# Two function tables, one for logarithms and one for exponentials, in place of one for both, in the mixer of a hybrid encoder

**Profile.** The page is one execution under the profiler, slowest core; times in us unless marked ns, Lnnn a source line. Parts: engine busy times, 40 slices in busy tenths (PEclk is TensorE's granted clock), DMA queues, the critical chain, the costliest instruction groups (busy, mean ns, idle before and its releaser), DMA issues.

```text
span 3158.8 us, 56237 instructions
## 1 busy us (share of the span) xinstructions
PE 3048.6 (97%) x20767; PEld 2626.6 (83%) x20767; DVE 2079.1 (66%) x3474; ACT 1587.3 (50%) x2617; POOL 616.0 (20%) x517
## 2 busy tenths in 40 slices
PE   8999998999999999999999999988899999999998
PEld 7899887777888888888788998877788888888886
DVE  5775555777777777445568655577767777765554
ACT  5555653336555555444455556433365555544444
POOL 2000453440221222000000005434402222120000
PEclk9999998999999999999999999999899999999999
DMA  6666101114656656666556660021256565666654
GB/s 206 177 182 191 54 2 60 61 55 149 198 186 191 191 183 202 216 193 191 165 175 183 190 178 22 2 66 61 72 176 194 179 199 186 191 199 214 191 185 151
DMA packets 265227, 479.22 MB, mean 152 GB/s; under 512 B 17314, under 2 KB 81148, under 8 KB 264380
## 3 DMA queue, kind: packets, MB, share of 16 engines
q1 hardware_dynamic: 265020, 476.48, 49.3%
HBM read 474.32 MB, written 2.10 MB: 151 GB/s over the span
## 4 chain that ended last, share of the span: by engine, by line
PE 88%; DVE 8%; issue 1%; ACT 1%; DVEq 1%; POOL 0%; SPq 0%; DMA 0%; ACTq 0%; POOLq 0%
PE ps L643 87%; PE ps L647 1%; DVE wlo L1802 1%; DVE scores L2195 1%; DVE upair L1815 0%; DVE XS L1852 0%; DVE TN L1861 0%; DVE AR L2222 0%; DVE H L1834 0%; POOL H L580 0%; DVE TN L2247 0%; ACT whi L1272 0%; ACT XS L1272 0%; DVE st L1876 0%; DVE YB L1888 0%
## 5 line engine op out<-in xcount | busy, mean ns | idle before, releaser
L1802 DVE TENSOR_TENSOR wlo<-ring,whi 128x1024 fp32r<-128x1024 f32 (+4 forms) x905 | 1094.6, 1227 | 673.6 <-ACT whi L1272 667.8
L643 PE MATMUL ps<-upair,whi 128*128 128x512 f32 x4032 | 1405.2, 393 | 6.1 <-DVE upair L1815 5.5
L1272 ACT ACTIVATE whi<-ring 128x1024 fp32r<-128x1024 f32 (+4 forms) x947 | 941.5, 1002 | 794.4 <-PE ps L643 728.3
L643 PE MATMUL ps<-upair,wlo 128*128 128x256 f32 x4032 | 1130.1, 280 | 0.0
L643 PEld LDWEIGHTS ps<-upair,whi 128*128 128x128 f32 x4032 | 756.3, 188 | 175.7 <-issue 6.1
L643 PEld LDWEIGHTS ps<-upair,wlo 128*128 128x128 f32 x4032 | 763.6, 189 | 0.3 <-issue 0.2
L643 PE MATMUL ps<-whi,upair 128*128 128x390 f32 (+2 forms) x1280 | 367.4, 364 | 0.0
L625 POOL TENSOR_TENSOR YB<-YB 128x1024 f32<-128x1024 f32 x22 | 125.3, 5695 | 828.8 <-DVE YB L1825 828.8
L643 PE MATMUL ps<-whi,ghi 128*128 128x512 f32 x704 | 274.6, 390 | 0.0
L643 PE MATMUL ps<-whi,glo 128*128 128x512 f32 x704 | 274.2, 390 | 0.0
L643 PE MATMUL ps<-wlo,ghi 128*128 128x512 f32 x704 | 274.2, 389 | 0.0
(11 more groups left out here) (311 smaller groups left out, 3582.8 us busy)
## 6 DMA issues: line engine op xcount, KB each, us to landing
ring<-in_w_up_dram SPq DMA_DIRECT2D x352, 512.0 KB, 3.9
ring<-in_w_down_dram SPq DMA_DIRECT2D x176, 512.0 KB, 4.3
ring<-in_w_in_dram SPq DMA_DIRECT2D x128, 384.0 KB, 3.6
ring<-in_w_out_dram SPq DMA_DIRECT2D x64, 512.0 KB, 3.8
ring<-in_w_ple_gate_dram SPq DMA_DIRECT2D x64, 512.0 KB, 4.2
ring<-in_w_in_dram SPq DMA_DIRECT2D x51, 512.0 KB, 4.5
ring<-in_w_in_dram SPq DMA_DIRECT2D x64, 390.0 KB, 3.5
ring<-in_w_in_dram SPq DMA_DIRECT2D x32, 396.0 KB, 3.6
```

Of the source, the lines that this page charges most:

```text
L643: return pe.matmul(o_, a, b, start=start, stop=stop, skip_group_check=True)
L1272: return act.activation(o_, i_, f, **kw)
L1802: v.tensor_tensor(wlo[:, slot % RING, :, 0:w], ring[:, slot % RING, :, 0:w], whi[:, slot % RING, :, 0:w].bitcast(F32), SUB).then_inc(S["lo ...
```

**Starting point.**

| what | before |
|---|---|
| time, median of 3 (lowest to highest) | 3161.6 us (3160.6 to 3163.49) |
| the profiled execution: time, span | 3160.6 us, 3158.8 us |
| TensorE matmul busy | 3048.6 us, 97% |
| VectorE busy | 2079.1 us, 66% |
| ScalarE busy | 1587.3 us, 50% |
| table loads on ScalarE | 34 (24 automatic, 6 of L1294, 4 of L1297), 1283 ns each |
| the chain that ended last: PE, DVE, ACT | 88%, 8%, 1% |
| TensorE granted clock, mean | 0.982 |

**Reference program.**

```python
def _rwkv7_mix(z, ...):                                    # SEQ = 256 tokens, DEPTH = 2 layers, D_MODEL = 2048
    kk = _l2_normalize((k * k_k).reshape(B, T, RW_HEADS, RW_HEAD_DIM)).reshape(B, T, W)
...
    xs = (r, decay, kd, v, -kk, bvec)                      # both directions of time, 8 heads of 64
    _, ys = lax.scan(step, S0, xs)                         # S = S * w + (S a) b + v k
    y = jnp.moveaxis(ys[:, 0] + jnp.flip(ys[:, 1], axis=0), 0, 1)
    var = jnp.mean(jnp.square(y - mean), axis=-1, keepdims=True)
    y = ((y - mean) * lax.rsqrt(var + RW_LN_EPS)).reshape(B, T, W) * ln_g + ln_b
    return (y + bonus) * g

def _gated_deltanet_mix(z, ...):                           # 6 heads of 128
    q = _l2_normalize(q) * GD_HEAD_DIM ** -0.5
    k = _l2_normalize(k)
    g = -jnp.exp(a_log) * jax.nn.softplus(za + dt_bias)
    o = _dir_merge(_chunk_gated_delta(...))                # triangular solve in chunks
    return _rms_norm(o, norm_g) * jax.nn.silu(zgate)

def _mlstm_mix(z, ...):                                    # 6 heads of 128
    ig = _softcap(zi + i_bias)
    lf = jax.nn.log_sigmoid(_softcap(zf + f_bias))
    h = _dir_merge(_mlstm_chunked(...))
    return _rms_norm(h, norm_g) * jax.nn.sigmoid(o)

def reference(x, p, ...):
    h = x
    for i in range(DEPTH):
        z = _rms_norm(h, norm_mix[i]) @ w_in[i]
        z_rw, z_gd, z_ml = jnp.split(z, ...)
        y = jnp.concatenate([_rwkv7_mix(z_rw, ...), _gated_deltanet_mix(z_gd, ...), _mlstm_mix(z_ml, ...)], axis=-1)
        h = h + y @ w_out[i]
        up = _dwconv_centred(_rms_norm(h, norm_ffn[i]) @ w_up[i], ffn_conv_w[i]) + ffn_conv_b[i]
        gate, val = jnp.split(up, 2, axis=-1)
        h = h + (jax.nn.silu(gate) * val) @ w_down[i]
        u = _rms_norm(h, norm_ple[i])
        h = h + jax.nn.sigmoid(u @ w_ple_gate[i]) * (p[i] @ w_ple_proj[i])
    return _rms_norm(h, norm_final)
```

**Modification.**

`natural_log_exp_and_others`, which held both functions, is no longer loaded. `ready_logs` loads `natural_log` and `ready_exps` loads `exp_and_others`. The first stands at level 0 of every channel pair but the last, and in the head pairs ahead of three of the logarithms; the second stands behind the logarithms of `rw_norms`. Elsewhere, `gate_factors` included, the loads by hand are gone, and the automatic ones stand directly ahead of the activation that needs them.

```diff
--- before.py
+++ after.py
@@ -1290,11 +1290,11 @@
                 return a(small[:, 2:2 + NT], small[:, 0:NT], ACT.Sqrt, scale=1.0 / D, bias=epsb[:, 0:1])\
                     .then_inc(S["rms_ready"], 1)
 
-            def ready_norms():
-                act.preload_act_table_set("natural_log_exp_and_others")
-
-            def ready_gate_logs():
+            def ready_logs():
                 act.preload_act_table_set("natural_log")
+
+            def ready_exps():
+                act.preload_act_table_set("exp_and_others")
 
             def rsqrt(o_, i_, scale, bias):
                 a(o_, i_, ACT.Ln, scale=scale, bias=bias)
@@ -1320,6 +1320,7 @@
                     if c > 1:
                         act.wait_ge(S["rw_var"], n - 1)
                         a(st[:, 2, :], st[:, 1, :], ACT.Ln, scale=1.0 / 64, bias=epsb[:, 1:2])
+                    ready_exps()
                 if exps:
                     act.drain()
                     a(ch[:, 3, :], ch[:, 3, :], ACT.Exp, scale=-0.5)
@@ -1439,7 +1440,6 @@
                     if (i, k) == (NB - 4, 4):
                         rw_keys(0)
                     if (i, k) == (NB - 3, 4):
-                        ready_norms()
                         rw_norms(0, act.snap(L * RC), True, False, (3, 7))
                     if (i, k) == (NB - 3, 8):
                         rw_norms(0, act.snap(L * RC), False, True, (3, 7))
@@ -1509,7 +1509,6 @@
                         act.wait_ge(S["gd_sp"], L + 1)
                         a(gpar[:, 1, :], gpar[:, 1, :], ACT.Exp)
                         a(gx[:, 1, :, :], gx[:, 1, :, :], ACT.Exp, scale=-1.0)
-                        ready_gate_logs()
                         act.drain()
                         a(gx[:, 1, :, :], gx[:, 1, :, :], ACT.Ln, bias=epsb[:, 2:3]).then_inc(S["gd_ln"], 1)
                         act.wait_ge(S["ml_x"], L + 1)
@@ -1553,8 +1550,7 @@
                                 last.then_inc(S["rw_scc"], 1)
                             if more:
                                 rw_keys(c + 1)
-                                if c == 0:
-                                    ready_norms()
+                                ready_logs()
                         if lv == 1:
                             for d in range(2):
                                 act.wait_ge(S["rw_sc"], n6 + (d + 5))
```

**Effect.** The kernel now needs 0.57% more time.

The changed kernel took 3179.0 us (median of 4 runs, 3175.67 to 3181.02) against 3162.55 us for the kernel before (median of 4 runs): 16.5 us more. The measured ratio, which is not that of these two medians, is 1.0057 with a 95% interval of 1.0037 to 1.0079, some 18 us; all 15 runs of the changed kernel lie between 3175.67 and 3197.62 us. Measured once more it was 3178.31 us against 3164.85 us, 1.0042 (1.0028 to 1.0055), or 13.5 us. It is slower by some 13 to 18 us.

The account below looks back on a forecast made before the run. TensorE was taken to bound the kernel nearly everywhere (97% busy). Terms of 2.6 + 1.3 + 1.0 + 0.6 + 0.9 = 6.4 us a layer, 12.8 for two, less 1.5, gave 11.3 us more: 3173 us, range 3165 to 3185.

Parts of the forecast that it names:

- 56 loads more, 72 us of ScalarE: Both layers: about 28 table loads more in each, at 1.28 us, some 72 us of ScalarE in all, most of it hidden.
- The two loads ahead of the row scales, 2.6 us: Last channel pair: logarithm and exponential of the row scales, on the chain, now need two loads, 2.6 us a layer.
- The gates' exponentials, 1.3 us: Last channel pair: they lose the load that stood ready in idle time and pay 1.3 us before copies TensorE waits for.
- A microsecond of waiting taken as a microsecond of time: Mixing stage of each layer: unhidden load time was summed directly as lost time, 6.4 us a layer, with no clock term.
- Channel pairs 0 to 2, 0.6 us a layer: Channel pairs before the last: five loads more a layer, counted at 0.2 us a pair, 0.6 in the sum.
- The four loads behind the last channel pair, 1.0 us: Behind the pairs: four loads follow the wait ended at 498.91; VectorE is on the chain, so 1 of 5.1 us counts.
- The head pairs, 0.9 us a layer: Three head pairs: 16 loads a layer, mostly fitting into ScalarE's idle time; 0.3 us allowed for each pair.
- 1.5 us given back later: Whole kernel: of 12.8 us for two layers, some 1.5 us expected to be given back by later waits.

**Why the prediction was right in direction and range, and short by some microseconds.**

**The main cause: three table loads a layer that now stand on the chain of waits in the last RWKV channel pair (4.0 us a layer), and a lower clock of TensorE that goes with them (0.7 to 0.8 us a layer in that pair, and 2.2 us from the first to the second head pair, the latter in layer 1 not in every trace).** With this pair alone changed the kernel took 1.0032 (1.0019 to 1.0045) of the time before; with 40 loads more behind it, and this pair left as it was, 1.0000 (0.9983 to 1.0017). With all 90 loads kept, but the pair's row scales and their two loads moved to where ScalarE is idle, it took 1.0011 (0.9994 to 1.0027), where the changed kernel has 1.0042 to 1.0057; that move also takes the scales' own logarithm and exponential off the chain, 1.0 us a layer. Row scales are the reciprocal square roots of the channel pair before. Two of the three loads stand ahead of their logarithm and exponential and had no match before; the third, ahead of the gates' exponentials, replaced one that the kernel before had in idle time.

What each stage lost, by the start of the same matmul in a second trace of either kernel:

| stage | layer 0 | layer 1 | predicted a layer |
|---|---|---|---|
| channel pairs 0 to 2 | 0.0 | 0.0 | 0.6 |
| last channel pair | 4.6 | 4.8 | 3.9 |
| from its end to the first head pair's inversion | -0.1 | -0.3 | 1.0 |
| first to second head pair (TensorE's clock) | 2.2 | 2.3 | 0 |
| end of the last head pair | 0.8 | 0.9 | 0.9, over three pairs |

These are 7.5 and 7.7 us. Ahead of the mixing stage of layer 0 the changed kernel was 1.6 us earlier in this pair of traces, and between the two mixing stages it gained 0.8 us, in code that the change does not touch; that leaves 12.8 us, against 12.9 between the two spans (3174.2 and 3161.3 us) and 13.5 by the medians of that measurement.

**56 loads more, 72 us of ScalarE.** Right: 34 loads became 90, at 1283 ns each, and busy time grew by 69.9 us. Only about a fifth of it reached the span.

**The two loads ahead of the row scales, 2.6 us.** Right. They stood on the chain, and in both layers the matmul that waits for that stretch came 2.7 us later. A load cost 1.28 us and some hundredths up to the next activation: in the trace one load starts at 467.28 and the activation behind it at 468.57. The Trainium skill, page "ScalarE: Activation LUTs", section "What ACT_TABLE_LOAD costs", gives 1283 ns for the load, and the trace agrees; it adds about 1380 ns for a drain, 2.66 us in all for every switch, and this trace does not show that second part, as the whole switch took 1.35 us, half of the 2.7 us of the two. As an estimate by the figure of that page of the Trainium skill, the two loads would have come to 5.3 us.

**The gates' exponentials, 1.3 us.** Right: 1.3 us in each layer. The load that stood in idle time before was now put directly ahead of the activation, at 487.53, behind the copy of TT at 487.13 that had waited for TensorE. The size is read from the traces; no run changed this load alone.

**A microsecond of waiting taken as a microsecond of time: the failed step.** This cost 0.7 to 0.8 us a layer in the last channel pair and 2.2 us in the head pairs. TensorE's idle before its next matmuls grew from 1.87 to 4.57 us, and then it ran at 1.2 GHz for longer: in layer 0 the granted clock of the stretch behind fell from 0.69 to 0.59, and the same 64x64 matmuls took 65 ns a piece in place of 37. The Trainium skill, page "TensorE: Matmul & The Clock Gate", Part 1, says that the array's clock stands at half by default and that activity releases it; the rows of layer 0 agree as far as they go, since the low level lasted longer behind the longer idle. The length of the idle alone does not settle it. Behind an idle of 1.87 us the kernel before had 1.00 in the last pair of layer 1 in one trace and 0.77 in another, and with the row scales moved an idle of 0.84 us was followed by 1.00 in layer 0 and by 0.78 in layer 1.

The head pairs show it more strangely: in layer 0, from the first to the second one, the granted clock was 0.83 in place of 0.88, and 2.2 us went, also in the kernel in which only the channel pair some 100 us earlier had been changed. Before:

```profile
579.00:607.00 28.00, 23.95 (x261) 18.99 (x259) 23.17 (x58) 9.18 (x16) 18.45 (x15) 0.88 0.18 62
```

With the last channel pair alone changed:

```profile
582.00:612.40 30.40, 25.88 (x254) 20.34 (x254) 23.30 (x58) 9.48 (x17) 20.48 (x16) 0.83 0.23 77
```

In layer 0 this loss was there in all three traces with the two loads ahead of the row scales in the last channel pair, and in none of the five without them. In layer 1 it did not follow the loads as cleanly. Both traces of the changed kernel lost 2.2 us there against the second trace of the kernel before, but the kernel with the last channel pair alone changed lost 0.0, and the first trace of the kernel before, without these loads and with the full clock in the pair ahead, was itself 2.35 us longer there than the second. So in layer 0 the loss goes with the loads in eight traces of eight; in layer 1 it depends on the execution as well, and how a shift of a few microseconds sets the clock a hundred microseconds on is not shown.

**Channel pairs 0 to 2, 0.6 us a layer.** Wrong: they lost 0.0 us in both layers.

**The four loads behind the last channel pair, 1.0 us.** Wrong, next to nothing: the first of them ran at 493.90, ahead of the wait that all four were said to follow, and the matmuls behind the other three came 0.3 us later, which the changed kernel had made up by the first head pair's inversion. With all that lies behind the pairs changed and nothing else, this stretch lost 0.1 to 0.2 us, and the time was 1.0000 of before.

**The head pairs, 0.9 us a layer.** Right in sum, by luck, since the prediction had 0.3 us in each: the first two cost nothing, and the last paid 0.9 us. Before, ScalarE's logarithm and exponential were over while VectorE split a weight slot; with a load between them VectorE had to wait, as its timeline in the changed kernel shows:

```profile
717.59 1.22 DVE L1801 TENSOR_TENSOR wlo<-ring,whi 128x1024 fp32r<-128x1024 f32 x1
719.59 0.69 DVE L1880 TENSOR_TENSOR heads<-heads,st 128x512 f32<-128x512 f32 x1 [0.78 <-ACT st L1272]
```

In the kernel before, the second instruction followed the first without a gap:

```profile
712.97 1.22 DVE L1802 TENSOR_TENSOR wlo<-ring,whi 128x1024 fp32r<-128x1024 f32 x1
714.10 0.68 DVE L1881 TENSOR_TENSOR heads<-heads,st 128x512 f32<-128x512 f32 x1
```

**1.5 us given back later.** Nothing of the kind was seen: from the end of the last head pair of layer 1 to the end of the kernel the two traces of the changed kernel stayed 15.7 and 15.3 us behind the first of the kernel before, within 0.2 us.

Without the clock the terms come to 12.8 us predicted and 9.8 measured (2.7 + 1.3 + 0.0 + 0.9 in each layer); the clock adds 5.9 us in the two layers (0.7 and 0.8 in the last channel pair, 2.2 in each layer's head pairs). So that 3173 us came near is in part luck: 3.2 us were forecast for places that lost next to nothing, and made up for about half of what the clock cost.

**What to carry to other kernels.**

Price an instruction on an engine that is half idle by the place where it stands, not by its number: 40 table loads beside other work cost nothing here that the times show (0.9 us a layer in the trace), and 6 on the chain of waits, three a layer, cost 8 us directly and, in the two traces compared, some 6 us more through TensorE's clock. When two functions are used in turn under a tight wait, keep them in one table set there, or put the load by hand where the engine is idle. An automatic load stands directly ahead of its activation, so behind whatever the instruction before it waited for, as the load at 487.53 does; only where the wait is the activation's own does the load run ahead of it, as the load at 493.90 did, whose activation started at 501.52. And when a wait of TensorE grows from 1.9 to 4.6 us, look at the granted clock of the stretch behind it, as the time lost can be more than the wait, and take more than one trace of either kernel.

**What the runs showed of the hardware.**

- Two executions of one program can differ in where TensorE's clock is low: the kernel before had 1.00 of it in the last pair of layer 1 in one trace and 0.77 in another, 3.0 us apart, and 2.35 us of it came back in the head pairs behind. A difference of 3 us between two single traces at such a place needs a second trace before it is given to a change.
- Otherwise two traces of one kernel repeat very closely: the last pair of layer 0 shifted by 2.71 us up to its level 1 in both traces of the changed kernel, and by 2.71 us in the kernel with that pair alone changed.
- The clock behind one and the same idle of TensorE was not the same in the two layers of one execution: with the row scales moved, the last channel pair had 0.84 us of idle and 1.00 of the clock in layer 0, and the same idle and 0.78 in layer 1.
